# Encoder block on eight cores: the end of the output halves, the halo banks, the bias scaling and the order of the first splits rearranged

## What was changed

1. The v halo shares bank 0 with the k halo (columns 256 to 511), its first matmul no longer starts a group of its own, and the head's tiles take banks 6, 7, 4, 5, 1, 6, 7, 4, 5, 7.
2. There are four split buffers; the split of tile w + 3 (`AHEAD`) stays where it was in the lists.
3. The split of q 1's weights comes before `sum_hi` and `sum_lo`, the one of q 2's comes on VectorE after the widening. TensorE runs all of q 0 and a slice of q 1 ahead of the reduction and four slices of q 1 behind it.
4. GpSimd masks the distances themselves (two selects over 384 columns, ahead of x_rstd, with a value so large that its smallest multiple is still a mask). ScalarE makes the eight biases from it by scaling, behind the hi of q 0 and ahead of the copies of k_lo.
5. SP issues the constants ahead of the weights of q 3, and VectorE uses them behind `value_lo`.
6. Output tiles 0 to 3 run over all row groups, tiles 4 to 7 row group by row group, in the order 4, 6, 5, 7. Each row group is normalised by VectorE while the next one is computed. In the last one VectorE multiplies by the gain (into `closing`) before the power is there; then ScalarE scales the first half and issues its store, VectorE scales the second and SP stores it.

```diff
...
 MASKED = -1e30
+FAR = -MASKED * 2.0 ** 8
 T = S // CORES
...
 NW = len(TILES)
-SPLITS = 3
+SPLITS = 4
+AHEAD = 3
 RAWS = 3
...
-DENSE_BANK = {t: (6, 7, 4, 5)[i % 4] if t in HEAD_TILES else 6 + i % 2 for i, t in enumerate(DENSE)}
+HEAD_BANKS = (6, 7, 4, 5, 1, 6, 7, 4, 5, 7)
+DENSE_BANK = {t: HEAD_BANKS[i] if t in HEAD_TILES else 6 + i % 2 for i, t in enumerate(DENSE)}
 BEFORE = {t: max((i for i, o in enumerate(DENSE[:n]) if DENSE_BANK[o] == DENSE_BANK[t]), default=None)
...
 EARLY = 2
+CONSTANTS_AT = INDEX[("q", 3)]
 HALF = D // 2
...
         dist = prod[:, 0:3, :].rearrange("p a b -> p (a b)")
+        closing = u_flat[:, 0:D]
...
         mix_bank, pv_bank, t_bank = bank[1], bank[2], bank[3:6]
-        halo_bank = {"k": bank[0], "v": bank[1]}
+        halo_bank = {"k": bank[0][:, 0:HALO], "v": bank[0][:, HALO:2 * HALO]}
         ssq_bank = bank[2][:, 0:8 * NT]
...
         dist_abs = sem("dist_abs")
+        bias_scaled = sem("bias_scaled")
         ones_done = sem("ones_done")
...
         y_scaled = sem("y_scaled")
-        y_norm_end = sem("y_norm_end")
+        y_gained = sem("y_gained")
         stored = sem("stored")
...
         N_CONST = 5
-        N_MADE = 17
+        N_MADE = 9
...
             load_weight(2)
-            load_constants()
             for w in range(RAWS, NW):
+                if w == CONSTANTS_AT:
+                    load_constants()
                 if w == RESIDUAL_AT[0]:
...
-            sp.wait_ge(y_norm, 1)
-            sp.dma_start(out[0:P, 0:T], y[:, 0, 0:T]).then_inc(stored, 16)
-            sp.wait_ge(y_norm_end, 1)
-            sp.dma_start(out[0:P, T:D], y[:, 0, T:D]).then_inc(stored, 16)
-            for m in range(1, NB):
+            for m in range(NB - 1):
                 for half in range(2):
                     cols = slice(half * T, (half + 1) * T)
-                    sp.wait_ge(y_norm, 2 * m + half)
+                    sp.wait_ge(y_norm, 2 * m + half + 1)
                     sp.dma_start(out[m * P:(m + 1) * P, cols], y[:, m, cols]).then_inc(stored, 16)
+            sp.wait_ge(y_norm, 2 * NB - 1)
+            sp.dma_start(out[(NB - 1) * P:NB * P, T:D], closing[:, T:D]).then_inc(stored, 16)
             sp.wait_ge(stored, 16 * 2 * NB)
...
+            pool.wait_ge(dist_abs, 1)
+            nc.gpsimd.affine_select(out=dist, in_=dist, compare_op=ALU.is_ge, fill=FAR,
+                                    base=0, pattern=[[1, 3 * P]], channel_multiplier=-1)\
+                     .then_inc(made, 1)
+            pool.wait_ge(made, 6)
+            nc.gpsimd.affine_select(out=dist, in_=dist, compare_op=ALU.is_ge, fill=FAR,
+                                    base=2 * P, pattern=[[-1, 3 * P]], channel_multiplier=1)\
+                     .then_inc(made, 1)
+
             pool.wait_ge(x_ms_done, 1)
...
-            pool.wait_ge(dist_abs, 1)
-            for hd in range(NH):
-                nc.gpsimd.tensor_scalar(bias[:, hd, :], dist, -(2.0 ** -(hd + 1)), 1.0,
-                                        ALU.mult, ALU.mult).then_inc(made, 1)
-            pool.wait_ge(made, 13)
-            nc.gpsimd.affine_select(out=bias[:, :, :], in_=bias[:, :, :], compare_op=ALU.is_ge, fill=MASKED,
-                                    base=0, pattern=[[0, NH], [1, 3 * P]], channel_multiplier=-1)\
-                     .then_inc(made, 1)
-            pool.wait_ge(made, 14)
-            nc.gpsimd.affine_select(out=bias[:, :, :], in_=bias[:, :, :], compare_op=ALU.is_ge, fill=MASKED,
-                                    base=2 * P, pattern=[[0, NH], [-1, 3 * P]], channel_multiplier=1)\
-                     .then_inc(made, 1)
-
-            pool.wait_ge(made, 15)
+            pool.wait_ge(bias_scaled, 1)
             pool.wait_ge(const_in, 16 * N_CONST)
...
                                     ALU.add).then_inc(made, 1)
-            pool.wait_ge(made, 16)
+            pool.wait_ge(made, 8)
             nc.gpsimd.tensor_scalar(bias[:, :, 0:P], bias[:, :, 0:P], 1.0, edges[:, 0:1], ALU.mult,
...
                                         ALU.pow).then_inc(y_rstd_done, 1)
-                if m == 0:
-
-                    pool.wait_ge(y_scaled, m + 1)
-                    nc.gpsimd.tensor_tensor(y[:, m, T:D], y[:, m, T:D], g_final[:, T:D],
-                                            ALU.mult).then_inc(y_norm_end, 1)
...
+            def scale_distances():
+
+                act.wait_ge(made, 7)
+                for hd in range(NH):
+                    ins = nc.scalar.activation(bias[:, hd, :], dist, ACT.Copy, scale=-(2.0 ** -(hd + 1)))
+                ins.then_inc(bias_scaled, 1)
+
             def key_lo_both():
...
                 for t in tiles:
-                    split(INDEX[t] + SPLITS)
-
+                    split(INDEX[t] + AHEAD)
+
+            split(INDEX[("k", 0)] + AHEAD)
             sum_hi()
-            split(INDEX[("k", 0)] + SPLITS)
-            split(INDEX[("v", 0)] + SPLITS)
+            split(INDEX[("v", 0)] + AHEAD)
             keep_rstd()
             for j in range(4):
-                split(INDEX[("q", j)] + SPLITS)
+                split(INDEX[("q", j)] + AHEAD)
                 if j == 0:
...
                 if j == 1:
+                    scale_distances()
                     key_lo_both()
...
                 finish([t])
-            for i in range(len(OUT_TILES) - SPLITS):
-                split(INDEX[("out", i)] + SPLITS)
+            for i in range(len(OUT_TILES) - AHEAD):
+                split(INDEX[("out", i)] + AHEAD)
...
                                          accum_out=y_ssq[:, m, half:half + 1]).then_inc(y_sq, 1)
-                    if m == 1 and half == 0:
-
-                        act.wait_ge(y_rstd_done, 1)
-                        nc.scalar.activation(y[:, 0, T:D], y[:, 0, T:D], ACT.Copy,
-                                             scale=y_rstd[:, 0:1]).then_inc(y_scaled, 1)
+
+            act.wait_ge(y_gained, 1)
+            act.wait_ge(y_rstd_done, NB)
+            nc.scalar.activation(closing[:, 0:T], closing[:, 0:T], ACT.Copy,
+                                 scale=y_rstd[:, NB - 1:NB]).then_inc(y_scaled, 1)
+            act.wait_ge(y_scaled, 1)
+            act.dma_start(out[(NB - 1) * P:NB * P, 0:T], closing[:, 0:T]).then_inc(stored, 16)
...
+            split(INDEX[("k", 0)] + AHEAD)
             sum_lo()
-            dve.wait_ge(const_in, 16 * N_CONST)
-            nc.vector.tensor_scalar(minus_sink[:, :], sink[:, :], -1.0, None, ALU.mult).then_inc(const_done, 1)
-            nc.vector.tensor_scalar(half_scale[:, :], half_scale[:, :], 0.5, None,
-                                    ALU.mult).then_inc(const_done, 1)
-            nc.vector.reciprocal(recip[:, :, :, :], recip[:, :, :, :]).then_inc(const_done, 1)
-            dve.wait_ge(const_done, 3)
+            def constants():
+                dve.wait_ge(const_in, 16 * N_CONST)
+                nc.vector.tensor_scalar(minus_sink[:, :], sink[:, :], -1.0, None,
+                                        ALU.mult).then_inc(const_done, 1)
+                nc.vector.tensor_scalar(half_scale[:, :], half_scale[:, :], 0.5, None,
+                                        ALU.mult).then_inc(const_done, 1)
+                nc.vector.reciprocal(recip[:, :, :, :], recip[:, :, :, :]).then_inc(const_done, 1)
+                dve.wait_ge(const_done, 3)
...
                     nc.vector.tensor_tensor(halo(to),
-                                            halo_bank[kind][:, 0:HALO].rearrange("p (b t) -> p b t", b=2),
+                                            halo_bank[kind].rearrange("p (b t) -> p b t", b=2),
                                             halo(rstd_row[:, :]), ALU.mult)
...
+            def apply_gain(half):
+                cols = slice(half * T, (half + 1) * T)
+                dve.wait_ge(y_done, 2 * (NB - 1) + half + 1)
+                nc.vector.tensor_tensor(closing[:, cols], y[:, NB - 1, cols], g_final[:, cols],
+                                        ALU.mult).then_inc(y_gained, 1)
+
             def finish(tiles):
...
                 for t in tiles:
-                    split(INDEX[t] + SPLITS)
-
-            split(INDEX[("k", 0)] + SPLITS)
+                    split(INDEX[t] + AHEAD)
+
             mean_squares()
-            split(INDEX[("v", 0)] + SPLITS)
             widen_rstd()
+            split(INDEX[("v", 0)] + AHEAD)
             read_dense(("k", 0))
...
                 read_dense(("q", j))
-                split(INDEX[("q", j)] + SPLITS)
+                split(INDEX[("q", j)] + AHEAD)
                 if j == 0:
...
             value_lo()
+            constants()
             for j in range(4):
...
                 if j < 3:
-                    split(INDEX[("za", j)] + SPLITS)
+                    split(INDEX[("za", j)] + AHEAD)
                     silu(("za", j))
...
                     silu(HEAD_TILES[-1])
-                    split(INDEX[HEAD_TILES[-1]] + SPLITS)
+                    split(INDEX[HEAD_TILES[-1]] + AHEAD)
                     read_dense(tiles[-1])
```

(43 more changed lines are left out.)

## The program it belongs to

```python
h = rms_norm(x, norm_g[l])
proj = jnp.einsum('bsd,de->bse', h, w_in[l])
q, k, v, z_a, u_b, z_b, g_a, g_b = jnp.split(proj, offsets, axis=-1)
attn = windowed_gqa(q, k, v, attn_sink[l]) * jax.nn.silu(z_a)
y_a = jnp.einsum('bsc,cd->bsd', attn, w_branch_a[l])
pool = multiscale_pool(u_b, pool_w[l], pool_scale[l]) * jax.nn.silu(z_b)
y_b = jnp.einsum('bsc,cd->bsd', pool, w_branch_b[l])
merged = jax.nn.sigmoid(g_a) * y_a + jax.nn.sigmoid(g_b) * y_b
x = x + jnp.einsum('bsd,de->bse', merged, w_out[l])
...
return rms_norm(x, final_norm_g)
```

## The kernel as it stood

| | us |
|---|---|
| median of 3 runs | 348.84 |
| lowest of the 3 | 348.43 |
| the profiled execution | 348.46 |
| its span on the slowest core (core 0) | 346.7 |
| spans of the eight cores | 344.4 to 346.7 |
| VectorE, ScalarE, GpSimd busy on core 0 | 213.9, 159.1, 65.9 |

### Its profile

One profiled execution on the slowest core, in us unless ns is written; L12 is line 12 of the kernel. 1 busy time (PEld: TensorE's weight loads), 2 busy tenths in 40 slices (PEclk: granted clock), 3 DMA queues, 4 the chain that ended last, 5 costly groups with the idle time before them and its releaser, 6 DMA issues.

```text
span 346.7 us, 4197 instructions; the slowest of 8 cores (344.4 to 346.7 us)
## 1 busy us (share of the span) xinstructions
PE 334.1 (96%) x1596; PEld 275.3 (79%) x1596; DVE 213.9 (62%) x339; ACT 159.1 (46%) x282; POOL 65.9 (19%) x58
## 2 busy tenths in 40 slices
PE   7999999999999999999999999999999999999991
PEld 4777787889898998988788888888888888888881
DVE  3598699757798989987645535353535353512166
ACT  3693455436678878776533131313223231312142
POOL 1070990000205438165500000000000000000031
PEclk9999999999999999999999999999999999999997
DMA  7972313222001121103274351322223222230014
GB/s 192 281 214 107 121 63 115 80 94 85 8 9 53 62 70 61 70 20 108 95 225 158 125 182 64 120 74 110 99 84 121 78 106 94 88 124 0 0 61 183
DMA packets 12213, 34.67 MB, mean 100 GB/s; under 512 B 2336, under 2 KB 2848, under 8 KB 12192
## 3 DMA queue, kind: packets, MB, share of 16 engines
q1 hardware_dynamic: 12048, 34.39, 29.4%
q10 hardware_dynamic: 144, 0.00, 0.0%
HBM read 32.29 MB, written 2.10 MB: 99 GB/s over the span
## 4 chain that ended last, share of the span: by engine, by line
PE 78%; DVE 10%; DMA 3%; issue 3%; ACT 3%; SPq 1%; POOL 1%; POOLq 0%; DVEq 0%
PE bank L1042 23%; PE bank L1044 23%; PE bank L1043 23%; PE bank L1150 3%; DMA arena_f<-in_x_t 3%; DVE w_lo L717 2%; DVE h_lo L723 2%; PE bank L1135 2%; PE bank L1137 2%; PE bank L1163 2%; PE bank L1162 2%; DVE k_lo L821 1%; DVE u L752 1%; ACT h_hi L496 1%; POOL x_rstd L374 1%
## 5 line engine op out<-in xcount | busy, mean ns | idle before, releaser
L1042 PE MATMUL bank<-h_hi,w_hi 128*128 128x512 f32 (+1 forms) x288 | 107.8, 374 | 1.2 <-DVE w_lo L717 1.2
L1044 PE MATMUL bank<-h_hi,w_lo 128*128 128x512 f32 (+1 forms) x288 | 106.7, 371 | 0.0
L1043 PE MATMUL bank<-h_lo,w_hi 128*128 128x512 f32 (+1 forms) x288 | 106.7, 371 | 0.0
L717 DVE TENSOR_TENSOR w_lo<-raw,w_hi 128x1024 fp32r<-128x1024 f32 (+1 forms) x52 | 63.9, 1235 | 53.0 <-ACT w_hi L491 52.9
L1042 PEld LDWEIGHTS bank<-h_hi,w_hi 128*128 128x128 f32 x288 | 54.2, 188 | 11.2 <-DVE w_lo L717 1.8
L1044 PEld LDWEIGHTS bank<-h_hi,w_lo 128*128 128x128 f32 x288 | 54.2, 188 | 10.1
L1043 PEld LDWEIGHTS bank<-h_lo,w_hi 128*128 128x128 f32 x288 | 54.2, 188 | 9.5
L491 ACT ACTIVATE w_hi<-raw 128x1024 fp32r<-128x1024 f32 (+1 forms) x52 | 51.0, 990 | 20.3 <-PE bank L1044 20.2
L473 POOL TENSOR_TENSOR y_rstd<-y_ms,minus_half 128x1 f32<-128x1 f32 x4 | 2.7, 663 | 162.9 <-DVE y_ms L951 162.9
L587 ACT ACTIVATE arena_f<-arena_f 128x512 f32<-128x512 f32 x16 | 10.1, 634 | 45.8 <-DVE arena_f L815 45.8
L815 DVE TENSOR_TENSOR arena_f<-bank,rstd_row 128x512 f32<-128x512 f32 x26 | 17.8, 686 | 18.8 <-PE bank L1044 18.8
(11 more groups left out here) (143 smaller groups left out, 524.0 us busy)
## 6 DMA issues: line engine op xcount, KB each, us to landing
raw<-in_w_in SPq DMA_DIRECT2D x32, 512.0 KB, 3.3
raw<-in_w_ab SPq DMA_DIRECT2D x8, 512.0 KB, 3.4
raw<-in_w_out SPq DMA_DIRECT2D x8, 512.0 KB, 3.2
arena_f<-in_x_t SPq DMA_DIRECT2D x8, 384.0 KB, 10.7
arena_f<-in_x SPq DMA_DIRECT2D x4, 512.0 KB, 5.1
out<-arena_f SPq DMA_DIRECT2D x8, 256.0 KB, 2.1
raw<-in_w_in SPq DMA_DIRECT2D x4, 256.0 KB, 5.9
g_final<-in_final_g SPq DMA_DIRECT2D x1, 512.0 KB, 15.5
```

The lines of the kernel that those rows point to most:

```text
L717: nc.vector.tensor_tensor(w_lo[:, w % SPLITS, 0:n], raw[:, w % RAWS, 0:n], w_hi[:, w % SPLITS, 0:n].bitcast(F32), ALU.subtract).then_inc(s ...
L1042: nc.tensor.matmul(dst, a[0], b[0], start=start, stop=False)
L1043: nc.tensor.matmul(dst, a[0], b[1], start=False, stop=False)
L1044: return nc.tensor.matmul(dst, a[1], b[0], start=False, stop=stop)
```

## Expected

TensorE, busy 334.1 of 346.7 us, was the bound, leaving three head stops and the end to win. Head 2.0 plus end 1.1 gave 3.1 us off 348.46: 345.4, so 345.6 for the median; 8 in 10 within 344.3 to 347.5.

## Timing with the edit

New time over old: 0.9906, so faster.

| | before | after |
|---|---|---|
| median | 348.70 us | 345.02 us (344.56 to 346.02) |
| profiled execution, its span | 348.46, 346.7 (core 0) | 344.56, 342.8 (core 6) |
| start of q 0, mean of 8 cores | 26.67 | 26.94 |
| start of q 0 to start of za 0 | 27.33 | 24.90 |
| start of za 0 to end of the last matmul | 284.29 | 284.12 |

The ratio is 0.9906, with a 95% interval of 0.9886 to 0.9926. The head gave 2.4 us and the tail 0.9. The slowest cores differ by more than the mean, 3.9 us of span: 2.7 in the head, 0.9 in the tail, 0.7 in the middle, less 0.5 for a later q 0 (a core starts q 0 anywhere from 25.6 to 27.7 us).

What follows compares the result with a forecast made beforehand.

Steps and rivals of the forecast that it cites:

- Step 1: Head matmuls: same number and size; v halo to bank 0, q 2 to bank 1; price 0.
- Step 2: GpSimd's two small selects, 0.5 us each, push VectorE's additions of squares back by 0.8 us; bounds 0 to 1.6.
- Steps 3 and 4: Before the reduction: q 1's split precedes ss_lo, ready at 33.7; TensorE still stops 0.2 to 0.25 us instead of 0.46.
- The sum of the stops: TensorE's three head stops total 2.03 us, plus 0.3 for slower first matmuls after them.
- Step 5: Reduction to transposes: x_rstd loses 1.0 us, the chain takes 4.2 against TensorE's 4.39, so the 0.82 us stop goes.
- Step 6: Before za 0: GpSimd's bias multiplications and large selects leave VectorE's weight split, so the 0.75 us stop goes.
- Step 7: ScalarE's eight scalings take 3.3 us, at most 4.1, in its idle time; k_lo copied from about 50.1, not 50.82.
- Step 8: VectorE before za 3 can follow a TensorE up to 2.15 us earlier; beyond that TensorE waits for the first scores' maxima.
- Step 9: Four split buffers instead of three at the same distance of three: price 0.
- The end: After the last matmul: arithmetic ends 1.4 us earlier, stores lose 0.3, so 1.1 us gained; bounds 0.2 to 1.4.
- Clock: Rival, chance 0.10: the granted clock falls after the pause and the reduction's 8-column matmuls, costing 2 us: 347.5 us.
- Slower by DMA order: Rival, chance 0.05: q 1 and q 2 weights delay the last k inputs by 4.8 us: 350.2 us.

Runs made afterwards that it cites:

- the end alone: The kernel before with only the new end (closing buffer, joint last output halves, split last scalings, four split buffers), head unchanged: 348.03 us, ratio 0.9981.
- the old order on the new kernel: The kernel after with the head's former order of splits, sums and reduction put back: 347.66 us, ratio 0.9966.
- the 2.6 us stop: TensorE's wait before za 0 in the kernel after with the bias multiplications and both large selects back on GpSimd: ratio 1.003 in the second run.

## Afterwards

### Why the prediction was right or wrong, point by point

- **What bounds the kernel.** Right. Head and tail changed, and nothing between them beyond the scatter of the middle.
- **Step 1, banks at price 0.** Right for the change as it stands, incomplete as a step: q 2 in bank 6 does stop once it comes earlier, 0.25 us. The step named that case ("if the reads of k came later than q 2's start") without pricing it. The sum didn't suffer, since the change has the bank.
- **Step 2, selects delay the additions by 0.8 us.** Mis-sized. From w_lo's start to the last addition's end 5.62 us pass (26.10 to 31.72), 5.20 before: 0.4 us. Each select ends 0.37 us after the VectorE row that was under way (27.68 and 27.31; 28.85 and 28.48), so most of its 0.88 and 1.03 us is waiting, and its own time would be near the lower figure of the step, an eighth of the large select (0.35); that is an estimate from these rows.
- **Steps 3 and 4, a stop of 0.2 to 0.25 us remains.** Wrong, as the consequence of step 2: from q 0's start ss_lo is ready after 5.99 us (33.72 less 27.73), TensorE asks after 6.29. That stop and its restart, 0.35 us, were deducted for nothing.
- **The sum of the stops, 2.03 + 0.3.** A little low on the slowest core: from start to start the three stops of core 0 take 0.85, 1.21 and 1.02 us where 0.23, 0.24 and 0.03 are ordinary, together 2.58, where the step had 2.33. The reduction's 12 matmuls take 1.36 us behind a stop and 1.26 without, a further 0.1. Together that is core 0's 2.7 us. The head's mean gain over the cores is 2.43, as two of them had no stop at the reduction and a third one of 0.1 us.
- **Step 5, x_rstd loses 1.0 us.** Right for x_rstd: 0.9, and putting VectorE's split back brings it back; the order alone does it. But it is only half of what the stop cost, and by this step alone about 0.1 us of stop would have been left, as an estimate: its chain of 4.2 us was set against 4.39 of TensorE's work, which takes only 4.12 to 4.14 in the kernel after. The chain takes 3.7 us (3.63 to the copy's end), since the copy no longer runs beside GpSimd's multiplications (0.3) and the mean no longer waits behind q 1's split (0.2, and 0.1 of the reduction). The step named neither, so its margin is luck.
- **Step 6, the bias off GpSimd.** Right that the stop goes, but its price was read as the 0.75 us seen. The price of that cause with the rest changed is 2.85 us by the heads (27.75 less 24.90) and about 4.3 by the ratios, since the clock falls behind so long a stop. The rule of the Trainium skill, "SBUF — State Buffer", section "Who interferes with whom", that a two-input VectorE instruction and a GpSimd one exclude each other for a whole instruction, agrees with k_lo's 6.14 us for 1.92 beside two selects.
- **Step 7, eight scalings in 3.3 us, k_lo copied from 50.1.** Right: 3.40, and 50.18. The second agrees better than it should, since core 6 starts q 0 0.5 us later than core 0 did: counted from q 0 the copies start at 22.45, forecast 22.85.
- **Step 8, the cover is thin.** Right in kind, and the stop then comes at the scores, as named; mis-sized. By its 2.15 us TensorE, which came 2.7 us earlier, would have waited there, and it had 0.65 us to spare. From q 0's start VectorE reads za 3 2.6 us earlier than before (47.70 against 50.30), and the first maximum had been 0.8 us ahead of the third score already (78.71 and 79.53 in the kernel before), which the step left out.
- **Step 9 and the constants.** Constants: right, nothing in the new order. The four buffers were not tried apart from the end.
- **The end, 1.1 us.** Right within 0.2: arithmetic 3.1 us after the last matmul (forecast 3.05), y_rstd 0.55, the stores 0.4 us longer (forecast 0.3), the tail 0.9. The last output landed 2.6 us after its issue, under the 3 us that would have been a sign of being wrong. The rule of the Trainium skill, "DMA: Bandwidth & Descriptors", section "Issuing engines are not separate DMA queues", that another issuing engine saves issue time alone, agrees with the tail of 6.33 us when one engine issues both stores.
- **The rivals.** Head gives half: no. The end gives little: no, though 0.65 us by the ratio of the end alone is under its tail. Clock: it fell on no core of the kernel after; the rival had a pause that no longer exists. Slower by DMA order: no; h_hi waits are 1.4 us on core 6 against 1.0 on core 0, but 0.2 to 2.3 over the eight cores and 0.3 to 2.5 in the kernel before; q 0 starts 0.3 us later in the mean, but with the constants early, so with q 1's weights behind them again, it starts at 27.32, and in the kernel with the end alone, whose head is that of before, at 27.30. So neither is the change's.
- **The median**, 345.02 against 345.6, is 0.6 us under the forecast: the 0.35 us of the stop that didn't remain, the 0.25 by which the three stops were dearer and the 0.1 of the reduction, less 0.15 of the tail. That this adds up to within 0.1 us is chance, as executions alone scatter from 344.56 to 346.02.

### What to carry to other kernels

A stop's length in the profile is what its cause costs beside all other stops, not what the cause would cost alone: work out when each input of the waiting instruction is ready, measured from a fixed point such as q 0's start, and redo that once the earlier stops are gone, as a part of it moves with them. Work on GpSimd is priced by what it does to the two-input VectorE instructions beside it; here 11 us of GpSimd's work, replaced by 3.4 us in ScalarE's idle time, were worth 2.85 us of the head, almost four times the 0.75 us of the stop that the profile put down to them. A chain that ends a stop is priced row by row to its end: the copy and the mean were half of the stop at the transposes, and neither looked slow. After such a move, measure the slack that is left with a few added copies of the moved instruction, as that is the room for the next change.

### What the runs showed of the hardware

- **The clock falls behind stops in the head, on some cores.** Among kernels with the old order (before, the end alone, the old order on the new kernel) 15 of 24 core records have a stop at the reduction, whose 8-column matmuls follow it; the granted clock fell behind it on 3 of those (0.55, 0.80 and 0.52 in the stretch from 34 to 36 us), on none of the other 9 (eight without a stop there, one with 0.1 us). Behind the 2.6 us stop it fell on 5 of 8. In the kernel after, and in five variants of it that have neither of the two, it was 1.00 from 30 to 60 us on all 48 core records. Without the stops the fall did not occur; why it follows a stop on some cores and not on others stays open. On the core of before whose clock fell the head took 27.65 us, no longer than on core 0: the slower matmuls took up the time of the next stops. With the old order on the new kernel, which has less of such time, the core whose clock fell took 27.60 us where the others with a stop took 26.3 to 26.6.
- **A copy with one SBUF input also slows beside GpSimd.** The broadcast copy of x_rstd takes 0.88 us on every core of the four kernels in which GpSimd's multiplications start beside it (as in the row at 37.01 above), and 0.56 on every core of the ten others. The kernel after, core 6:

```profile
37.09 0.56 DVE L788 COPY u<-x_rstd 128x768 f32<-128x768 f32 x1 [1.47 <-POOL x_rstd L388]
```

- **The tail scatters between cores** by 0.8 us (5.95 to 6.80) though its arithmetic takes 3.1 us everywhere it was read; what sets the last store's landing on a core was not found.
